# A hybrid decoder layer on eight cores: late quarters of the conditioning weights issued ahead of w_out, second group of x behind the first value projection, norm transposes ahead of the output projection, and four smaller reorderings

## What was changed

Seven edits. Group 1's four x tiles are issued by the sync engine after the first zi instead of after the second f; in the setup all of group 1's norm squares, scaling, transposes and modulation move behind zv and zu. Quarters 0 to 3 of the conditioning weights are issued ahead of w_out. In rounds with norm transposes these stand ahead of `wo` on TensorE, and their modulation ahead of the state copy and the output square on ScalarE. The transposes `tr` that close a round, up to tile 13, use bank 4 instead of one of the rotation. The sample's `kt` moves from the end of round 20 to behind the first feed-forward unit of round 21, and `norm_rstd("B")` to behind the value gain. Group C of x1 is loaded after the rounds instead of in round 22. In the second feed-forward group, the first three blocks' part 0 comes ahead of their parts 1 and 2.

```diff
@@ -34,7 +34,7 @@
 FIRST = {"0": 1, "1": 5, "2": 9, "3": 13, "A": 1, "B": 5, "C": 9, "D": 13}
 CBLOCKS = {2: (0, 1, 2, 3), 3: (4, 5, 6, 7)}
 UNITS = [(0, j, 0) for j in range(3)] + [(0, j, 1) for j in range(3)] + [(0, j, p) for j in range(3, NJ) for p in range(2)]
-UNITS += [(1, j, p) for j in range(NJ) for p in range(3)]
+UNITS += [(1, j, 0) for j in range(3)] + [(1, j, p) for j in range(3) for p in (1, 2)] + [(1, j, p) for j in range(3, NJ) for p in range(3)]
 BLOCKS = [(sg, j, w) for sg in range(2) for j in range(NJ) for w in ("gate", "up")]
 NRING = 8
 DOWN = [list(range(1, 9)), list(range(9, 17)) + [0]]
@@ -103,9 +103,9 @@
     out = [("trc", "0", c) for c in range(4)] + [("ada", 1), ("ada", 0)] + [("trc", "0", c) for c in range(4, 8)]
     for p in range(2):
         out += [("f", 1, 2 * p), ("f", 1, 2 * p + 1), ("q", 1, 2 * p), ("q", 1, 2 * p + 1)]
-    out += [("zi", i) for i in (1, 2, 3, 4)] + [("wsT",)] + [("trc", "1", c) for c in range(4)]
-    out += [("zv", i) for i in (1, 2, 3, 4)] + [("rws",), ("rep",)] + [("trc", "1", c) for c in range(4, 8)]
-    out += [("zu", i) for i in (1, 2, 3, 4)]
+    out += [("zi", i) for i in (1, 2, 3, 4)] + [("wsT",)]
+    out += [("zv", i) for i in (1, 2, 3, 4)] + [("rws",), ("rep",)]
+    out += [("zu", i) for i in (1, 2, 3, 4)] + [("trc", "1", c) for c in range(8)]
     out += [("zg", i) for i in (1, 2, 3, 4)]
     out += [("adq",) + q for q in QUARTERS[0:2]]
     for R in ROUNDS:
@@ -118,13 +118,18 @@
         if R == 9:
             out.append(("gr", 0))
         seqs = [("seq", j) for j in SEQ_AT.get(R, [])]
-        out += units[0:1] + seqs[0:1]
+        out += units[0:1]
+        if R == 21:
+            out.append(("kt", 0))
+        out += seqs[0:1]
         if v is not None:
             out.append(("zv", v))
         if m is not None:
             out += [("ds", m), ("o", m)]
         if R == 9:
             out += [("gb", 0), ("q",) + gh]
+        if s < 5:
+            out += [("trc", NORM_OF_SLOT[s], c) for c in CBLOCKS.get(r, ())]
         if x is not None and R < 24:
             out.append(("wo", x))
         if R == 21:
@@ -133,8 +138,6 @@
             out += [u, q]
             if R == 21 and n == 0:
                 out += [("trc", "B", c) for c in range(4, 8)]
-        if s < 5:
-            out += [("trc", NORM_OF_SLOT[s], c) for c in CBLOCKS.get(r, ())]
         if v is not None:
             if R != 9:
                 out.append(("q",) + gh)
@@ -143,8 +146,6 @@
                 out += [("tS", "S1", 0), ("tS", "S1", 1)]
             out.append(("zu", v))
         out += [("adq",) + q for q in QUARTERS_AT.get(R, ())]
-        if R == 20:
-            out.append(("kt", 0))
         if m is not None:
             out.append(("tr", m))
     out.append(("wo", 16))
@@ -413,7 +414,7 @@
                 bs = [4 + key[2]]
             elif nm == "zv" and 1 <= key[1] <= 4:
                 bs = [3 + key[1]]
-            elif nm == "ds" and key[1] < 14:
+            elif nm == "ds" and key[1] < 14 or nm == "tr" and 0 < key[1] < 14:
                 bs = [4]
             elif nm == "o":
                 bs = [5]
@@ -863,33 +864,26 @@
             norm_squares("0")
             for c in range(8):
                 modulate("0", c)
-            for h in range(2):
+            for h in range(3):
                 forget(1, h)
                 chunk_starts(1, h)
-            norm_squares("1")
-            forget(1, 2)
-            chunk_starts(1, 2)
             values(1)
-            values(2)
             forget(1, 3)
             chunk_starts(1, 3)
-            values(3)
-            values(4)
+            for i in (2, 3, 4):
+                values(i)
             e.wait_ge(*e_suP.by("wsT"))
             e.activation(out=wtmp, in_=bank(b_of("wsT")), func=AF.Copy).then_inc(*e_suA.at("ws"))
-            for c in range(4):
-                modulate("1", c)
             spatial_values(1)
             spatial_values(2)
-            modulate("1", 4)
-            modulate("1", 5)
+            norm_squares("1")
             spatial_values(3)
-            modulate("1", 6)
-            modulate("1", 7)
             for i in (1, 2, 3):
                 spatial_gate(i)
             spatial_values(4)
             spatial_gate(4)
+            for c in range(8):
+                modulate("1", c)
             for i in (1, 2, 3, 4):
                 output_gate(i)
             for R in ROUNDS:
@@ -907,12 +901,20 @@
                     chunk_starts(*gh)
                 seqs = SEQ_AT.get(R, [])
                 for u, j in zip(units[0:1], seqs[0:1]):
+                    if R == 21:
+                        silu(u)
+                        keys_out(0)
                     sequence(j)
-                    silu(u)
+                    if R > 21:
+                        silu(u)
                 if v is not None:
                     spatial_values(v)
                 if m is not None:
                     output_squares(m)
+                if s < 5:
+                    for c in CBLOCKS.get(r, ()):
+                        modulate(NORM_OF_SLOT[s], c)
+                if m is not None:
                     state_copy(m)
                 if R == 9:
                     gate_rows_spread(0)
@@ -933,9 +935,6 @@
                     norm_squares("S1")
                 if R == 20:
                     norm_squares("B")
-                if s < 5:
-                    for c in CBLOCKS.get(r, ()):
-                        modulate(NORM_OF_SLOT[s], c)
                 if r == 0 and s < 5:
                     norm_squares(NORM_OF_SLOT[s], range(2))
                 if v is not None:
@@ -946,8 +945,6 @@
                     if r == 0 and s < 5:
                         norm_squares(NORM_OF_SLOT[s], range(3, 4))
                     spatial_gate(v)
-                if R == 20:
-                    keys_out(0)
             for n, u in enumerate(REST):
                 silu(u)
                 if n == 0:
@@ -1222,8 +1219,6 @@
                 scan(1, h)
                 invert(1, h)
                 decay_q(1, h)
-                if h == 2:
-                    scale("1")
             e.wait_ge(*e_suA.by("ws"))
             e.tensor_tensor(out=wsT[:, 0].rearrange("p (h t) -> p h t", h=4), in0=wtmp.rearrange("p (h t) -> p h t", h=4), in1=bc(Mc[:, :], [[0, 4], [1, 128]]), op=ALU.mult).then_inc(*e_suD.at("ws0"))
             e.tensor_copy(out=wr.rearrange("p (h j i) -> p h j i", h=4, i=8), in_=bc(wtmp[0:8, 0:8], [[128, 4], [0, 16], [1, 8]])).then_inc(*e_suD.at("wr"))
@@ -1232,6 +1227,7 @@
             e.wait_ge(*e_suP.by("rws"))
             e.tensor_copy(out=rowsum[:], in_=bank(b_of("rws"))[:, 0:4]).then_inc(*e_suD.at("rs"))
             e.wait_ge(*e_suD.by("rs"))
+            e.wait_ge(*l_ln.all())
             for h in range(4):
                 i_ = e.tensor_scalar(out=Bias[:, 0, h * 128:(h + 1) * 128], in0=lnb[:, h * 128:(h + 1) * 128], scalar1=rowsum[:, h:h + 1],
                                      scalar2=colv[:, R_BS + h:R_BS + h + 1], op0=ALU.mult, op1=ALU.add)
@@ -1241,9 +1237,11 @@
             e.wait_ge(*e_suP.by("rep"))
             e.tensor_tensor(out=wsT[:, 1].rearrange("p (h t) -> p h t", h=4), in0=bank(b_of("rep")).rearrange("p (h t) -> p h t", h=4),
                             in1=bc(Ms[:, :], [[0, 4], [1, 128]]), op=ALU.mult).then_inc(*e_suD.at("ws1"))
-            for i in (3, 4):
-                stats(i)
-                normed_values(i)
+            stats(3)
+            normed_values(3)
+            scale("1")
+            stats(4)
+            normed_values(4)
             for i in (1, 2, 3, 4):
                 gate(i)
             for q in QUARTERS[0:2]:
@@ -1519,19 +1517,16 @@
                 if h < 3:
                     forget(1, h + 1)
                 decay_k(1, h)
-                if h == 1:
+            for i in (1, 2, 3, 4):
+                if i == 3:
                     norm_rstd("1")
-            for i in (1, 2):
                 value_rstd(i)
                 value_gain(i)
-                load_quarter(i - 1)
-            value_rstd(3)
-            value_gain(3)
-            e.dma_start(out=wO[:].rearrange("p (k n) -> p k n", k=8), in_=wout_v).then_inc(*l_wo.at(0))
-            value_rstd(4)
-            value_gain(4)
-            for n in range(2, 4):
-                load_quarter(n)
+                if i < 3:
+                    load_quarter(2 * i - 2)
+                    load_quarter(2 * i - 1)
+                elif i == 3:
+                    e.dma_start(out=wO[:].rearrange("p (k n) -> p k n", k=8), in_=wout_v).then_inc(*l_wo.at(0))
             keys(1)
             for R in ROUNDS:
                 s, r, v, gh, m, x = of_round(R)
@@ -1552,12 +1547,11 @@
                     decay_k(*gh)
                 if R < 23:
                     keys(R - 6)
-                if R == 20:
-                    norm_rstd("B")
                 if v is not None:
                     value_rstd(v)
                     value_gain(v)
                 if R == 20:
```

(6 more changed lines are left out.)

## The program it belongs to

```python
def decoder_layer(x, c, s0, lb, w_ada, b_ada, ...):      # x: 2048 x 1024 per prompt
    mod = silu(c) @ w_ada + b_ada                          # 6 sections of 1024
    sh1, sc1, g1, sh2, sc2, g2 = split(mod, 6)
    h = rmsnorm(x, norm_pre_mix) * (1 + sc1) + sh1
    zq, zf, zi, zg, zu, zv = split(h @ w_in, 6)             # 512 columns each
    oa, s_new = hgrn2_mixer(zq, zf, zi, zg, lb, gnorm_w, s0)   # gated recurrence, 4 heads of 128 x 128 state
    ob, v_rows = chunk_mlp_mixer(zu, zv, ln_g, ln_b, w_s, b_s) # gelu(zu) * (w_s @ layernorm(gelu(zv)) + b_s), chunks of 128
    m = concatenate([oa, ob]) @ w_out
    x = x + g1 * rmsnorm(m, norm_post_mix)
    h2 = rmsnorm(x, norm_pre_ffn) * (1 + sc2) + sh2
    f = (silu(h2 @ w_gate) * (h2 @ w_up)) @ w_down          # 2816 wide
    x = x + g2 * rmsnorm(f, norm_post_ffn)
    return x, s_new, v_rows
```

## The kernel as it stood

| | before |
|---|---|
| time, median of 3 runs | 1013.94 us (1006.71 to 1070.67) |
| profiled execution | 1006.66 us |
| its span (slowest core) | 1005.0 us (cores 989.5 to 1005.0) |
| TensorE matmul busy | 860.2 us, 86% |
| VectorE, ScalarE, GpSimd busy | 40%, 31%, 42% |
| granted TensorE clock, mean of that core | 0.948 |
| chain that ended last | TensorE 59%, DMA 16%, VectorE 8%, issue 7%, GpSimd 6%, ScalarE 3% |
| start of the setup's zi, zv, zu on TensorE | 72.99, 92.99, 106.75 us |
| TensorE waits in front of group 1's transposes | 4.37 us at 88.20, 3.04 us at 106.28 |
| first quarters in round 8, first wo | 144.28, 160.59 us |

### One profiled run, no edit

One profiled execution on the slowest core, in us unless ns is written; L12 is line 12 of the kernel. 1 busy time (PEld: TensorE's weight loads), 2 busy tenths in 40 slices (PEclk: granted clock), 3 DMA queues, 4 the chain that ended last, 5 costly groups with the idle time before them and its releaser, 6 DMA issues.

```text
span 1005.0 us, 15920 instructions; the slowest of 8 cores (989.5 to 1005.0 us)
## 1 busy us (share of the span) xinstructions
PE 860.2 (86%) x5104; PEld 439.4 (44%) x5104; DVE 398.5 (40%) x617; ACT 312.1 (31%) x647; POOL 425.5 (42%) x490
## 2 busy tenths in 40 slices
PE   0467849889899889489889999999989999999996
PEld 0423424444454445244344444444445555554442
DVE  1157447756976766736442132111212121211111
ACT  3123434445446344453223241112321111211110
POOL 3224655677667867635307182222312222201323
PEclk9988979999899999699999999999999999999998
DMA  9996892577623117566987999924346677620232
GB/s 179 153 199 93 133 181 23 94 180 107 113 83 120 65 43 181 112 119 129 238 167 138 114 150 145 123 76 149 124 105 63 65 75 72 64 22 25 102 126 84
DMA packets 158161, 113.89 MB, mean 113 GB/s; under 512 B 94577, under 2 KB 140785, under 8 KB 158082
## 3 DMA queue, kind: packets, MB, share of 16 engines
q0 software_dynamic: 124848, 49.82, 44.6%
q1 hardware_dynamic: 33234, 63.06, 19.4%
HBM read 139.86 MB, written 22.81 MB: 162 GB/s over the span
## 4 chain that ended last, share of the span: by engine, by line
PE 59%; DMA 16%; DVE 8%; issue 7%; POOL 6%; ACT 3%; POOLq 0%; DVEq 0%; SPq 0%; ACTq 0%
PE pp L448 37%; PE pp L616 15%; DMA Gbc<-w_ada 5%; DMA hT<-w_ada 4%; PE pp L479 3%; DMA qk<-w_gate 2%; PE pp L638 2%; DMA xa<-xp 2%; DVE Pb L1056 1%; POOL xr L1477 1%; DMA lng<-vecs 1%; DMA o_ss<-Gbc 1%; DVE xa L1013 1%; DMA Gbc<-s 1%; ACT junk L711 1%
## 5 line engine op out<-in xcount | busy, mean ns | idle before, releaser
L448 PE MATMUL pp<-hT,qk 128*128 128x512 bf16 x880 | 206.6, 390 | 6.3 <-ACT hT L747 3.1
L448 PEld LDWEIGHTS pp<-hT,qk 128*128 128x128 bf16 x880 | 86.5, 100 | 110.7 <-issue 20.4
L448 PE MATMUL pp<-wI,hT 128*128 128x512 bf16 x512 | 120.4, 391 | 12.3 <-DMA wI<-w_in 9.2
L1186 DVE SCALAR_TENSOR_TENSOR mt<-pp,rm,Gbc 128x1024 f32<-128x1024 f32 x34 | 43.5, 1279 | 152.7 <-POOL rm L1364 152.7
L711 ACT ACTIVATE junk<-pp 128x128 bf16<-128x128 f32 (+1 forms) x102 | 53.4, 523 | 158.9 <-PE pp L616 136.5
L1477 POOL TENSOR_TENSOR xr<-mt,xr 128x1024 f32<-128x1024 f32 x34 | 81.2, 2387 | 49.0 <-DVE mt L1186 49.0
L1362 POOL TENSOR_SCALAR rm<-ssm 128x1 f32<-128x1 f32 x34 | 7.7, 226 | 201.5 <-ACT junk L711 201.5
L1216 DVE TENSOR_TENSOR wI<-Pb,pp 128x512 bf16<-128x512 f32 x44 | 30.2, 687 | 139.6 <-ACT Pb L861 139.6
L1216 DVE TENSOR_TENSOR wI<-Pi,pp 128x512 bf16<-128x512 f32 x44 | 30.3, 688 | 136.9 <-ACT Pi L861 136.9
L448 PEld LDWEIGHTS pp<-wI,hT 128*128 128x128 bf16 x512 | 50.8, 101 | 76.2 <-issue 23.6
L479 PE MATMUL pp<-hT,wI 128*128 128x512 bf16 x256 | 69.3, 425 | 13.3 <-ACT hT L747 13.3
(11 more groups left out here) (253 smaller groups left out, 1335.0 us busy)
## 6 DMA issues: line engine op xcount, KB each, us to landing
x1d<-xr SPq DMA_DIRECT2D x17, 512.0 KB, 3.2
xr<-x1d SPq DMA_DIRECT2D x17, 512.0 KB, 3.7
qk<-w_gate POOLq DMA_DIRECT2D x33, 256.0 KB, 7.7
xa<-xp SPq DMA_DIRECT2D x16, 512.0 KB, 12.2
xr<-xp SPq DMA_DIRECT2D x16, 512.0 KB, 10.0
xa<-x1d SPq DMA_DIRECT2D x16, 512.0 KB, 6.7
yp<-xr SPq DMA_DIRECT2D x16, 512.0 KB, 2.7
qk<-w_up POOLq DMA_DIRECT2D x22, 256.0 KB, 7.8
```

Source lines behind the costliest of these rows:

```text
L448: i_ = e.matmul(out, lhsT=lhs(kc), rhs=rhs(kc), start=(kc == 0), stop=(kc == 7))
L1186: e.scalar_tensor_tensor(out=mt[:], in0=pr[:, :], scalar=rm[:, 0:1], in1=Gbc[:, smp, :], op0=ALU.mult, op1=ALU.mult).then_inc(*e_mt.at((ki ...
```

## Expected

TensorE, busy 86% of the span, was taken as the bound, with gains from its idle time. 22 - 3 + 8 + 3 + 7 + 4 + 2 = 43 us off about 1008 us, less some 4 us, gave 969 us, range 952 to 988.

## On the chip

The kernel now needs 2.7% less time.

| | before | changed |
|---|---|---|
| time, median of 4 runs | 1010.33 us | 981.41 us (980.37 to 983.67) |
| ratio, 95% interval | | 0.9731 (0.9674 to 0.9787) |
| profiled execution, its span | 1006.66, 1005.0 us | 983.67, 982.0 us |
| TensorE matmul busy | 860.2 us, 86% | 853.8 us, 87% |
| zi, zv, zu of the setup start | 72.99, 92.99, 106.75 us | 68.51, 78.10, 87.20 us |

The kernel is faster by 2.7%; 969 us in a range of 952 to 988 had been forecast. The median before counts one slow execution (1070.67 us); the ratios leave such executions out, and by them the gain is 27 us. The profiles are of the slowest core of each execution, core 5 before and core 1 after; where the cores differ much, ranges or medians over all eight are given. TensorE's busy time is 852 us before and 850 us after in the median of the cores, so its work stayed the same.

The account below looks back on a forecast made before the run.

Parts of the forecast that it names:

- two terms of the sum: Sample's kt behind one feed-forward unit, 7 us, and group C's load off the queue, 4 us.
- The setup: Setup and round 8's quarters together: about 22 us gained, of which 3 us given back to a later w_out.
- x behind the first value projection: Setup: zi waits 9.2 us for w_in columns sharing DMA engines with group 1's x; about 7 us taken back.
- the transposes behind zu: Setup: spares part of the 4.37 and 3.04 us waits, with modulation then right before zg; 3 us.
- the quarters of round 8: Third quarter issued earlier, ahead of w_out, lands in time: 11 us, plus 2 for the next quarter and slow clock.
- a later w_out: Setup: 3 us given back because w_out comes later in the queue.
- waits that move elsewhere: Whole kernel: some 4 us subtracted from the 43 us sum, with no place named.
- The norm transposes: Rounds: wo, some 3.5 us, covers six waits for modulated hT, 13.3 us; counted 8 us as quarters limit some rounds.
- The sample's kt: Sample's kt waits 10.4 us for GpSimd; one unit in front covers some 7 us.
- The second feed-forward group's first units: Start of the second feed-forward group: 2 us gained.
- Bank 4: Closing transposes of the rounds: bank 4 frees them from their 4.8 us wait; 3 us.
- Moving group C's load: Group C off the queue eases the 8.0 us wait on sample states; 4 us.

## Review

### Why the prediction was right in its direction and too large in its size

The cause of the gain: TensorE's work stayed the same (852 us busy before, 850 us after, medians over the cores) and its waits in the setup, in round 8 and at the norm transposes shrank. The setup's edits alone took the kernel from 1010.74 to 995.42 us; with the norm transposes put back behind the output projection the changed kernel took 990.75 instead of 981.41 us. These two, about 15 and 7 to 9 us, are most of the 27 us that were gained (29 us by the medians). The forecast was a gain of 39 us, and the time came out inside its range. That is in part the width of the range, 36 us: two terms of the sum, 11 us together, show nothing.

**The setup was put at 19 us and gave 15.** The terms were 7 us for x behind the first value projection, 3 us for the transposes behind zu, and 11 and 2 us for the quarters of round 8 (they add up to 23, written as about 22), less 3 us for a later w_out. The first term rested on TensorE's wait of 9.2 us for the projection's weights, which share the DMA engines with x. Over the cores that wait was 0.7 to 11.2 us, and where it was short TensorE stood inside the same projection instead, for ScalarE, which did the norm squares of x, and so waited for x to land, ahead of reading a bank that the projection needs. Core 1 of the kernel before, TensorE and then ScalarE:

```profile
80.77 5.18 PE L448 MATMUL pp<-wI,hT 128*128 128x512 bf16 x16 [12.38 <-ACT tb L759]
```

```profile
71.41 1.06 ACT L711 ACTIVATE junk<-xa 128x1024 bf16<-128x1024 f32 x1 [14.13 <-DMA xa<-xp]
```

The two waits together were 9.6 to 13.9 us by core (median 11.1) and are 2.4 to 6.4 us (median 5.5) in the changed kernel: nearly 6 us, and the move of the norm squares has a part in it that the prediction did not name. The waits in front of the transposes went from 7.6 to 6.6 us (medians), 1 us instead of 3. Round 8 began 9 us earlier (114.2 against 123.2 us, medians) where 10 us were forecast.

The waits on the quarters of round 8, 10.4 to 13.0 us by core, went; waits of 1.5 to 3.1 us on banks took their place. But the reason was only half right: with w_out ahead of the late quarters again, 4.3 to 8.1 us of the waits came back and the kernel took 984.45 us. The larger part came from w_out's earlier issue. With the transposes gone from in front of it the second value projection started at 78.10 instead of 92.99 us, and GpSimd, which issues these transfers between its steps on that projection's results, issued w_out 14 us earlier (99.1 against 113.5 us, medians).

**Where the queue gave back.** The prediction allowed 3 us for a w_out that would hold the first output projection (it waits 1.53 us, for ScalarE), and 4 us for waits that move elsewhere, without saying where. The first loss did not come. The moved waits did: one is for a mask, told below, and one comes three rounds later, where TensorE waits 4.4 to 8.1 us, by core, for a quarter of the conditioning weights in round 11. The issues of the changed kernel show why:

```profile
180.18 0.99 POOL L1348 DMA_DIRECT2D xS<-w_ada  x1
181.17 0.88 POOL L1348 DMA_DIRECT2D Gbc<-w_ada  x1
...
184.66 5.54 SPq L1613 DMA_DIRECT2D xa<-xp  x4
```

and the same three of the kernel before:

```profile
199.51 0.99 POOL L1350 DMA_DIRECT2D xS<-w_ada  x1
200.51 0.88 POOL L1350 DMA_DIRECT2D Gbc<-w_ada  x1
...
207.08 3.30 SPq L1619 DMA_DIRECT2D xa<-xp  x4
```

The transposes, now ahead of the output projection, free the buffer of x sooner, so 2 MB of x start 4 us behind the quarters instead of 7. And TensorE comes for the second quarter at 195 us, 14 us after its issue, where it came at 218 us, 18 us after it, before. Of the two transfers into that tile between 170 and 206 us, the one beside the load of x took the 21.6 us here:

```profile
DMA to landing us min/median/max: 12.0/16.8/21.6
```

The transfer itself became longer. Over the cores the second quarter of round 11 landed 18.5 to 22.1 us after its issue (median 21.2), against 8.9 to 19.6 us before (median 10.6; the profiled core, with 18.2 us, was one of two above 12) and 9.4 to 14.7 us with the load of x held until the quarters were used. So the load beside it is what it waits for.

The Trainium skill, "DMA: Bandwidth & Descriptors", section "Queues, rings and completion order", says that a DMA engine goes round the queues that have work, a packet at a time. A quarter would then share each engine with x once x is issued, and these landings agree with it.

With the load of x held the wait of round 11 went, but 24 us instead of 17 us passed from the fifth of VectorE's score masks, which stand behind that round, to the sixth: the load then lay beside the quarters of round 12. By tile 16's mask 2 to 3 us of the 7 us were left, and the time of the kernel (987.71 us) does not show them.

**The norm transposes were put at 8 us and gave 7 to 9.** The mechanism held: the output projection, 3.6 us of TensorE work, covers ScalarE's modulation, and the 13.3 us wait on hT went to zero at these projections. That only 8 us were counted, because quarters would limit some rounds, was right too: round 11 is that round.

**The sample's kt was put at 7 us and gave nothing: the step that failed.** In front of kt, four transposes of the sample's keys, TensorE waited 10.4 us for GpSimd, which makes these keys; the prediction took that wait for what held the round, and one feed-forward unit placed ahead of kt was to cover 7 us of it. Beside it ran a second chain that ended 7 us later. Before, at the turn of rounds 20 and 21, TensorE and then VectorE:

```profile
412.61 0.59 PE L506 MATMUL pp<-identb,hS 128*128 128x128 bf16 x4 [10.39 <-POOL hS L1431]
...
419.69 1.89 PE L448 MATMUL pp<-hT,qk 128*128 128x512 bf16 x8 [0.75 <-DVE scm L1102]
```

```profile
412.93 5.76 DVE L1013 TENSOR_SCALAR xa<-xa,rp 128x1024 f32<-128x1024 f32 x4
...
418.62 0.67 DVE L1102 TENSOR_TENSOR scm<-pp,Mc 128x512 bf16<-128x512 f32 x1
```

VectorE scales group B for 5.76 us ahead of tile 14's mask (scm, the mask on the scores, one for each tile), and the second half of the first feed-forward unit needs the bank that the mask reads. Before, kt's wait ended 7 us ahead of that, and the unit's own wait showed only its last 0.75 us. With kt moved, the unit waited for the mask in full:

```profile
387.82 6.18 DVE L1010 TENSOR_SCALAR xa<-xa,rp 128x1024 f32<-128x1024 f32 x4 [1.01 <-POOL rp L1362]
...
393.92 0.67 DVE L1099 TENSOR_TENSOR scm<-pp,Mc 128x512 bf16<-128x512 f32 x1
```

The unit's matmuls at 394.85 us waited 7.27 us for it. Two runs bear it out: with kt and group B's rstd put back the kernel took 979.81 us, not more, and with the mask ahead of the scaling the wait disappeared from the list and the stretch around it took 30 instead of 36 us. The first run undoes two edits at once; the rstd's move can have cost no more than the 1.01 us that VectorE idles for it (rp) above, so it does not hide 7 us of gain.

**The small terms.** The second feed-forward group's first units were put at 2 us; the waits of feed-forward units on hT fell from 3.1 to 0.6 us. Bank 4 was put at 3 us; the waits of the closing transposes on VectorE's decayed q (4.8 us) are gone, but those of other matmuls on it rose from 2.3 to 7.7 us in the two lists; with the setup's edits and without bank 4 both kinds together were 9.5 us, so 2 us at best. Moving group C's load was put at 4 us; the waits for the sample's states were 8.0 us before and 8.6 us after. None of the three was run alone, so these are readings of the lists and no more.

Together the setup's 15, the norm transposes' 7 to 9, bank 4's 2 at best and the 2.5 us of the last units, with nothing for kt and group C, make 26.5 to 28.5 us, where 43 us were summed and 39 us forecast.

### What to carry to other kernels

A long wait in the list is a bound on what removing it can give, not the gain: look at what the same engine needs next, and when that is ready, as at 419.69 us here. When a stretch is made shorter, look for transfers whose issue and use lie in it, and for what else is loaded between the two; the transfer can become longer just where there is less time for it, and delaying its competitor may move most of the wait one round on. An order that seems to be the cause may owe most of its gain to everything starting earlier; putting back the order alone tells the two apart. And the slowest core is one of eight: here it waited 9.2 us for weights where another waited 0.7 us for them and 13.2 us for ScalarE.

### What the runs showed of the hardware

A quarter of 512 KB, issued by GpSimd, landed 5.5 to 7.8 us after its issue with the queues nearly idle (the two of each core issued near 101 to 110 us before). The second of round 11's pair landed 8.9 to 19.6 us after its issue before, 9.4 to 14.7 us with the load of x held, and 18.5 to 22.1 us in the changed kernel, beside the load of x from another queue. The load pays as well: the median of its four tiles was 8.8 to 12.7 us, by core, beside the quarters in the changed kernel and 4.9 to 9.0 us with the load held.

A wait also costs behind its end. In the kernel before, eight 512-column matmuls took 1.89 us at 126.33 us, ahead of round 8's waits of 10.89 and 2.07 us, and 3.62 us at 148.17 us, behind them; TensorE's granted clock was 1.00 of full speed from 123 to 133 us and 0.50 from 147 to 152 us, the upper and the lower of its two levels.
